# A two-layer block on eight cores: the sparse keys' slot moved ahead of the forgetting values, and their attention made inside the last slot

## What was changed

The slot kk moves ahead of the two fv slots. Jobs of TensorE that stood between slots now stand inside them, as hooks ahead of a given token tile and chunk `(t, c)`: the turning of the query rows inside kk, the FOX scores and the rotation of the keys inside the first fv slot, the turning of the FOX weights and the hidden layer of the compression inside the second, and the FOX products and the scores of CMP, SLC and WIN inside vv. The vv slot and the core's own rows of `x` go to `acc[:, 1, 1]`, not to a ring bank. One landing place for own pieces (P_ATT0) goes away. VectorE and ScalarE do their parts in the new order.

```diff
-    s += [("fk", i) for i in range(2)] + [("kvc",)] + [("fv", i) for i in range(2)] + [("kk",), ("vv",)]
+    s += [("fk", i) for i in range(2)] + [("kvc",), ("kk",)] + [("fv", i) for i in range(2)] + [("vv",)]
...
-LATE = [P_GAIN, P_ATT0, P_X0, P_X1]
+LATE = [P_GAIN, P_X0, P_X1]
...
-            def proj_R(name, key, between=None):
-                b = bank(name).rearrange("p (t n) -> p t n", t=2)
+            def proj_R(name, key, hooks={}):
+                b = (bank(name) if name != ("vv",) else acc[:, 1, 1, :]).rearrange("p (t n) -> p t n", t=2)
...
                     for c in range(KC):
+                        if (t, c) in hooks:
+                            hooks[t, c]()
...
-            proj_R(("fv", 0), ("fv", 0), lambda: merges(0, 2))
+            def query_rows_T():
+                merges(0, 2)
+                for k, name in enumerate((("fqT",), ("nqT",))):
+                    pe.wait_ge(S("nq_rows" if k else "fq_rows"), 1)
+                    done(nc.tensor.transpose(bank(name)[:, 0:P], qrow[:, k, :], ident), name)
+            proj_T(("kk",), ("kk",), X2, query_rows_T)
             merges(2, 4)
-            for k, name in enumerate((("fqT",), ("nqT",))):
-                pe.wait_ge(S("nq_rows" if k else "fq_rows"), 1)
-                done(nc.tensor.transpose(bank(name)[:, 0:P], qrow[:, k, :], ident), name)
...
-            proj_R(("fv", 1), ("fv", 1), lambda: compress(0, 2))
+            def rotate_keys():
+                compress(0, 2)
+                score(FOX)
+                b = bank(("rope",)).rearrange("p (k t) -> p k t", k=2)
+                for k in range(2):
+                    ins = mm(b[:, k, :], K("rot"), kk[:, k, :], start=True, stop=True)
+                done(ins, ("rope",))
+            proj_R(("fv", 0), ("fv", 0), {(1, 0): rotate_keys})
             compress(2, 4)
-            score(FOX)
-            def compressed_hidden():
+            def hidden_rows():
                 merges(4, 6)
-                pe.wait_ge(S("crow_copied"), 1)
+                turn(FOX)
+                pe.wait_ge(S("rows_taken"), 2)
...
-                turn(FOX)
-            proj_T(("kk",), ("kk",), X2, compressed_hidden)
+            proj_R(("fv", 1), ("fv", 1), {(1, 0): hidden_rows, (1, 6): compressed_keys})
...
-            pv(FOX)
...
-            def between_values():
+            def after_decay():
+                pv(FOX)
+                score(CMP)
+            def select_scores():
                 merges(8, 10)
-                taken(pe, ("kk",))
...
-                score(CMP)
-                attended_T(0, of)
-            proj_R(("vv",), ("vv",), between_values)
-            merges(10, 12, True)
-            score(SLC)
-            turn(CMP)
+                score(SLC)
+                turn(CMP)
+            def window_scores():
+                attended_T(0, of)
+                score(WIN)
+                pv(CMP)
+            proj_R(("vv",), ("vv",), {(0, 4): after_decay, (1, 0): select_scores, (1, 4): window_scores})
+            merges(10, 11, True)
+            turn(SLC)
+            merges(11, 12)
+            turn(WIN)
             merges(12, 13)
-            score(WIN)
-            pv(CMP)
-            turn(SLC)
-            merges(13, 14)
             pv(SLC)
-            turn(WIN)
-            merges(14, 15)
             pv(WIN)
-            merges(15, 16)
+            merges(13, 16)
...
             link(tt(q2[:, :, 0:16], qrot[:, 0], qrot[:, 1], ALU.add), "nq_rows")
+            pieces(1)
+            b = got(dve, ("kk",)).rearrange("p (k t) -> p k t", k=2)
+            link(tt(kk, b, rows(b, slice(0, P)), ALU.mult), "bank_taken_dve")
+            link(V.tensor_copy(nqo, got(dve, ("nqT",))[:, 0:P]), "bank_taken_dve")
...
                     link(tt(kw[:, j, at], v, pos.unsqueeze(2).to_broadcast([P, 8, NCMP, 2]), ALU.add), "kw_part")
```

More of the change, by code:

```diff
@@ L114 @@
 NSPARE = 8
-P_XN1, P_XN0, P_GAIN, P_X0, P_X1, P_OH, P_LVL, P_ATT1, P_ATT2, P_ATT0 = range(3 * NR + NSPARE, 3 * NR + NSPARE + 10)
-NPLACE = 3 * NR + NSPARE + 10
+P_XN1, P_XN0, P_GAIN, P_X0, P_X1, P_OH, P_LVL, P_ATT1, P_ATT2 = range(3 * NR + NSPARE, 3 * NR + NSPARE + 9)
+NPLACE = 3 * NR + NSPARE + 9
 EARLY = [P_OH, P_LVL] + list(range(3 * NR, 3 * NR + NSPARE)) + [P_ATT1, P_ATT2, P_XN1, P_XN0]
-LATE = [P_GAIN, P_ATT0, P_X0, P_X1]
-FK, KVC, FV, KK, VV = 0, 4, 6, 10, 12
+LATE = [P_GAIN, P_X0, P_X1]
+FK, KVC, KK, FV, VV = 0, 4, 6, 8, 12
 def second_layer():
@@ L130, in second_layer @@
     order = [("s", FK), ("s", FK + 1)]
-    for k in (FK + 2, FK + 3, KVC, KVC + 1):
+    for k in (FK + 2, FK + 3, KVC, KVC + 1, KK, KK + 1):
         order += [("s", k)] + some(2)
@@ L134, in second_layer @@
         order += some(2) + [("s", k), ("s", k + 1)] + some(2)
-    for k in (KK, KK + 1):
-        order += [("s", k)] + some(2)
     order += some(2) + [("s", VV), ("s", VV + 1)]
@@ L161, in landings @@
     load(LATE[0], ("x_half", 12), first + 5)
-    load(LATE[1], ("x_rstd", 3), first + 7)
-    for at in LATE[2:]:
+    for at in LATE[1:]:
         load(at, ("x_rstd", 3), first + 7)
@@ L168, in landings @@
             at = place[NSPLIT + n]
-            if at not in (P_ATT0, P_ATT1, P_ATT2):
+            if at not in (P_ATT1, P_ATT2):
                 freed.append((at, ("own_used", n + 1)))
@@ L172, in landings @@
             at_split = n
-            if FV <= n < KK:
+            if 6 <= n < 10:
                 freed.append(((first + n) % NR, ("lo_ready", first + n + NR + 1)))
-            if n >= KK:
+            if n >= 10:
                 freed += [(NR * (1 + s) + (first + n) % NR, ("piece_free", first + n + 1)) for s in range(2)]
@@ L183, in landings @@
     groups = {P_GAIN: "xn", P_XN0: "xn", P_XN1: "xn", P_X0: "x", P_X1: "x", P_OH: "const", P_LVL: "const",
-              P_ATT0: "att", P_ATT1: "att", P_ATT2: "att"}
+              P_ATT1: "att", P_ATT2: "att"}
     groups.update({NR + n: f"pair{n % NR}" for n in range(2 * NR)})
@@ L223, in jobs, with job @@
     n = {}
-    def job(name, sem):
+    def job(name, sem, later=0):
         n[sem] = n.get(sem, 0) + 1
-        out.append((name, sem, n[sem]))
+        out.append((name, sem, n[sem] + later))
     def attention(units, u0):
@@ L296, in jobs @@
     norm(4, 1)
-    job(("ownR",), "bank_taken_dve")
     job(("ownT",), "bank_taken_dve")
@@ L305, in jobs @@
     job(("cT",), "bank_taken_dve")
-    job(("fv", 0), "bank_taken_act")
+    job(("kk",), "bank_taken_dve")
     job(("fqT",), "bank_taken_act")
@@ L309, in jobs @@
     job(("cO",), "bank_taken_dve")
-    job(("fv", 1), "bank_taken_act")
+    job(("fv", 0), "bank_taken_act")
     job(("score", FOX), "att_scaled")
-    job(("kk",), "bank_taken_dve")
-    job(("chid",), "bank_taken_act")
+    job(("rope",), "bank_taken_dve")
+    job(("fv", 1), "bank_taken_act", 1)
     job(("turn", FOX), "att_turned")
+    job(("chid",), "bank_taken_act", -1)
     job(("ck2",), "bank_taken_act")
@@ L318, in jobs @@
     job(("pv", FOX), "att_out")
-    job(("vv",), "bank_taken_act")
-    job(("rope",), "bank_taken_dve")
     job(("score", CMP), "att_scaled")
-    job(("ysT", 0), "ysT_ready")
     job(("score", SLC), "att_scaled")
     job(("turn", CMP), "att_turned")
+    job(("ysT", 0), "ysT_ready")
     job(("score", WIN), "att_scaled")
@@ L327, in jobs @@
     job(("turn", SLC), "att_turned")
+    job(("turn", WIN), "att_turned")
     job(("pv", SLC), "att_out")
-    job(("turn", WIN), "att_turned")
     job(("pv", WIN), "att_out")
@@ L528, in build @@
         further += [const[:, CONST["oh"][0] - NFIX:CONST["cosq"][0] - NFIX][:, k * PC:(k + 1) * PC] for k in range(2)]
-        further += [att[:, k * PC:(k + 1) * PC] for k in (1, 2, 0)]
+        further += [att[:, k * PC:(k + 1) * PC] for k in (1, 2)]
         assert len(further) == NPLACE - 3 * NR
@@ L783, in proj_T @@
                 done(ins, name)
-            def proj_R(name, key, between=None):
-                b = bank(name).rearrange("p (t n) -> p t n", t=2)
+            def proj_R(name, key, hooks={}):
+                b = (bank(name) if name != ("vv",) else acc[:, 1, 1, :]).rearrange("p (t n) -> p t n", t=2)
                 (q0, r0), (q1, r1_) = piece(key, 0), piece(key, 1)
                 for t in range(NT):
-                    if t and between:
-                        between()
                     tok = slice(t * P, (t + 1) * P)
                     for c in range(KC):
+                        if (t, c) in hooks:
+                            hooks[t, c]()
                         k = c % 4
@@ L799, in proj_R @@
                                   c == 0, c == KC - 1, q)
-                done(ins, name)
+                if name == ("vv",):
+                    ins.then_inc(S("rows_ready"), 1)
+                else:
+                    done(ins, name)
             def proj_acc(use, keys, src, need=None, hooks={}):
@@ L964, in pv @@
                 elif kind == "slc":
-                    taken(pe, ("vv",))
+                    pe.wait_ge(S("rows_taken"), 3)
```

(62 more changed lines are left out.)

## What the kernel has to compute

```python
def hybrid_mixer(h, w_in, fox_f_bias, cmp_pos, cmp_w1, cmp_w2, w_branch, w_out):
    proj = h @ w_in
    (fq, fk, fv, f_logit, nq, kc, vc, ksl, vsl, kwn, vwn,
     nsa_gate_logit, merge_logit) = split_columns(proj, IN_SPLITS)
    log_f = jax.nn.log_sigmoid(f_logit + fox_f_bias)
    y_fox = fox_attention(heads(fq, 8), heads(fk, 8), heads(fv, 8), log_f)
    q_nsa = apply_partial_rope(heads(nq, 8), cos, sin)
    k_slc = apply_partial_rope(heads(ksl, 2), cos, sin)
    k_win = apply_partial_rope(heads(kwn, 2), cos, sin)
    k_cmp, v_cmp, cmp_end = compress_kv(heads(kc, 2), heads(vc, 2), cmp_pos, cmp_w1, cmp_w2)
    k_cmp = apply_partial_rope(k_cmp, *rope_tables(cmp_end))
    y_nsa = nsa_attention(q_nsa, k_cmp, v_cmp, cmp_end, k_slc, heads(vsl, 2),
                          k_win, heads(vwn, 2), gates)   # compressed, selected, window branch
    g = jax.nn.sigmoid(merge_logit)
    up = jnp.einsum('bsnc,ncd->bsnd', ys, w_branch)
    return jnp.sum(g * up, axis=2) @ w_out

def second_block(x, ...):
    h = x
    h = h + hybrid_mixer(rmsnorm_2(h, norm_mix), ...)
    h = h + peer_ffn(rmsnorm_2(h, norm_ffn), ...)   # 16 experts of 16384 per head and token
    return rmsnorm_2(h, norm_final)
```

## The kernel as it stood

| | |
|---|---|
| median of 3 runs | 673.25 us |
| profiled execution's own time | 673.62 us |
| its span on the slowest core | 671.2 us |
| cores, spans | 665.3 to 671.2 us |
| TensorE busy | 582.9 us, 87% |
| VectorE busy | 424.6 us, 63% |
| ScalarE busy | 326.4 us, 49% |

### One profiled run, no edit

How to read it: one execution, slowest core, us unless ns; L and a number is a source line. 1 busy time by engine, 2 the same in 40 slices (tenths; PEclk the granted TensorE clock), 3 DMA queues, 4 the chain that set the end, 5 groups by cost and what they waited for, 6 DMA issues and landing times.

```text
span 671.2 us, 10859 instructions; the slowest of 8 cores (665.3 to 671.2 us)
## 1 busy us (share of the span) xinstructions
PE 582.9 (87%) x4206; PEld 479.3 (71%) x4206; DVE 424.6 (63%) x794; ACT 326.4 (49%) x587; POOL 37.9 (6%) x52
## 2 busy tenths in 40 slices
PE   2989999999988879999999999799988781777674
PEld 2989999998877779999999888588875441222221
DVE  2668667896587488988888644665633239633433
ACT  4687532485486577556555633655242521211112
POOL 1000000000000000000000000010000003232320
PEclk9989999999989999999999999989988696555555
DMA  8944658315445167988866565268979924999995
GB/s 240 306 138 154 185 163 213 117 64 188 144 134 162 32 187 231 299 286 282 270 208 189 184 196 187 92 221 259 328 259 297 330 95 159 320 343 333 335 344 177
DMA packets 36126, 145.25 MB, mean 216 GB/s; under 512 B 3944, under 2 KB 5224, under 8 KB 31852
## 3 DMA queue, kind: packets, MB, share of 16 engines
q1 hardware_dynamic: 28224, 102.94, 48.0%
q0 software_dynamic: 4752, 33.56, 14.7%
q10 hardware_dynamic: 3100, 8.07, 4.4%
HBM read 144.41 MB, written 1.19 MB: 217 GB/s over the span
## 4 chain that ended last, share of the span: by engine, by line
PE 65%; DMA 14%; DVE 11%; ACT 5%; issue 4%; SPq 0%; DVEq 0%; ACTq 0%; POOLq 0%
PE ring L676 11%; PE ring L679 11%; PE ring L680 11%; DMA sb_experts<-experts,sb_area 10%; PE acc L676 5%; PE acc L680 5%; PE acc L679 5%; DMA sb_raw<-wstream 4%; PE acc L860 3%; PE ring L985 2%; PE ring L1402 1%; PE ring L1046 1%; DVE sb_halves L1979 1%; PE acc L1382 1%; ACT sb_halves L1467 1%
## 5 line engine op out<-in xcount | busy, mean ns | idle before, releaser
L1467 ACT ACTIVATE sb_halves<-sb_raw 128x1024 fp32r<-128x1024 f32 x132 | 137.4, 1060 | 125.2 <-PE ring L676 67.7
L1979 DVE TENSOR_TENSOR sb_halves<-sb_raw,sb_halves 128x1024 fp32r<-128x1024 f32 x132 | 157.5, 1223 | 51.0 <-ACT sb_halves L1467 49.0
L676 PE MATMUL ring<-sb_XH,sb_halves 128*128 128x256 f32 x552 | 159.2, 288 | 2.2 <-DVE sb_halves L1979 2.0
L679 PE MATMUL ring<-sb_XL,sb_halves 128*128 128x256 f32 x552 | 157.6, 285 | 0.0
L680 PE MATMUL ring<-sb_XH,sb_halves 128*128 128x256 f32 x552 | 157.5, 285 | 0.0
L676 PEld LDWEIGHTS ring<-sb_XH,sb_halves 128*128 128x128 f32 x552 | 107.3, 194 | 4.9 <-issue 4.5
L680 PEld LDWEIGHTS ring<-sb_XH,sb_halves 128*128 128x128 f32 x552 | 107.3, 194 | 0.0
L679 PEld LDWEIGHTS ring<-sb_XL,sb_halves 128*128 128x128 f32 x552 | 107.2, 194 | 0.1
L1382 PE MATMUL acc<-sb_xrows,sb_row_hot 64*128 64x512 f32 x64 | 38.5, 705 | 37.1 <-DVE sb_area L2566 32.2
L2566 DVE SCALAR_TENSOR_TENSOR sb_area<-sb_experts,acc 128x1024 f32<-128x1024 f32 x28 | 34.1, 1221 | 45.6 <-DMA sb_experts<-experts,sb_area 43.6
L1382 PEld LDWEIGHTS acc<-sb_xrows,sb_row_hot 64*128 64x128 f32 x64 | 16.1, 309 | 63.4 <-DVE sb_area L2566 42.1
(11 more groups left out here) (410 smaller groups left out, 985.6 us busy)
## 6 DMA issues: line engine op xcount, KB each, us to landing
sb_raw<-wstream SPq DMA_DIRECT2D x132, 512.0 KB, 5.0
sb_area<-wstream SPq DMA_DIRECT2D x45, 512.0 KB, 7.9
sb_whole<-wstream SPq DMA_DIRECT2D x15, 512.0 KB, 7.4
sb_area<-gains ACTq DMA_DIRECT2D x3, 512.0 KB, 6.7
sb_area<-consts SPq DMA_DIRECT2D x1, 1510.0 KB, 21.3
sb_area<-mem ACTq DMA_DIRECT2D x1, 1024.0 KB, 15.3
relvec<-relrow ACTq DMA_DIRECT2D x1, 1024.0 KB
sb_keys<-keys ACTq DMA_DIRECT2D x1, 1024.0 KB, 10.9
```

The costliest lines, as they stand in the source:

```text
L676: ins = mm(out, w[0], x[0], start=first, stop=False)
L679: mm(out, w[0], x[1], start=False, stop=False)
L1467: A(hi[:, r, :], raw[:, r, :], ACT.Copy).then_inc(S("hi_ready"), 1)
L1979: tt(lo[:, r, :], raw[:, r, :], hi[:, r, :].bitcast(F32), ALU.subtract).then_inc(S("lo_ready"), 1)
```

## Forecast, written ahead of the run

TensorE's order was taken to set the pace, its matmuls gapless except at softmax waits: 673.25 - 7.1 (waits) - 2.5 (clock) + 4.0 (query rows) + 1.0 (compression) = 668.7 us, in 8 of 10 cases between 664.5 and 672.5.

## Measured

Change in run time: -1.4%.

The changed kernel takes 662.67 us (median of 4 runs, 662.6 to 663.85), the kernel before 672.77 us beside it: ratio 0.9857, 95% interval 0.9838 to 0.9877. One of the four runs of the kernel before, 687.22 us, was a slow one, with part of the cores at a lower clock; the ratio leaves it out, and against the median of the other three, 672.3 us, the changed kernel takes 9.6 us less. That is outside the predicted range and about twice the predicted gain. The profiled execution took 662.73 us.

What follows compares the result with a forecast made beforehand.

Steps and rivals of the forecast that it cites:

- the clock's term in the sum: Around the window-score and selected-product waits, clock 0.69 over 515 to 524 us; with TensorE full, 2.5 us back.
- The removed waits: 2.04 us ahead of turning the forgetting weights, 2.40 window scores, 2.65 selected products; all fall to about nothing: minus 7.1.
- half a slot or more ahead of their turning: Each score's place after the change, so its vector and scalar steps fit under matmuls of the last slot.
- The new wait at the query rows: Query turning inside the keys' slot: TensorE stands still from 470.9 to 474.9 until VectorE reaches the rows, plus 4.0 us.
- cancel against: Slow clock behind the new query-row wait should offset the one going away behind the old 2.04 us wait.
- The compression's wait: Compression inputs, now made after the keys' eviction, may make it wait another 1 us.
- The weight stream: Behind this stage, it and the expert gathers keep their bytes and only start earlier.
- one landing place fewer: For weights; part of the slow side, with a 7 us cost and waits in the last slot: 675 us.

## Afterwards

### Why the prediction was wrong

The main cause of the gain of 9.6 us is that the scores of the selected and window branches, with the turning and product of the compressed one, now lie inside the last slot, so that TensorE never waits there for a softmax and keeps its full clock. From the first merge pieces to the turning of the merged output the kernel took 65.16 us before and 57.44 after, in the mean of the cores. With that tail alone put back behind the last slot the stretch took 63.79 us, and the whole kernel was only 3.7 us faster than the kernel before, measured on the same chip. So about 6.35 of the 7.7 us hang on the tail's place; its jobs were moved together, and which of them matters most was not separated. The rest of the 7.7 belongs to the other moves together. A second cause, 2.5 to 3.0 us, is the bank of the core's own rows, which the forecast put at nothing. These are the steps that failed: the clock's term in the sum, 2.5 us where 4.8 were measured, and the missing term for the own rows.

**The removed waits had the right size, but one was read wrongly.** Three waits of 2.04, 2.40 and 2.65 us were forecast to go, as softmaxes that weren't ready, and all three are gone. The second one was no such wait. It stood ahead of the selected scores, not the window scores, and TensorE waited there for the ring bank of the last slot of values, which ScalarE emptied from 512.38 to 513.22 us. With the selected and window scores put back behind the slot this wait stayed away, so it didn't hang on their place. What removed it is the slot's move to the accumulation bank, or the compressed branch's exponentials, which now end before the slot does; which of the two stays open. That its 2.40 us came out right was luck. Nor do all scores stand half a slot or more ahead of their turning, as was said: the compressed and window ones stand a quarter of a slot ahead, the window ones 4.9 us on core 5 (510.22 to 515.12), and that was enough.

**The new wait at the query rows had the right size.** A standstill of 4.0 us inside the keys' slot was forecast from VectorE's order, and 2.19 + 1.55 = 3.74 us were measured. The one other place that was tried does not save it: with the query rows turned behind the slot both waits went, a wait of 3.83 us for the keys' eviction came in their place, and the stretch stayed at 57.33 us. The forecast let the lower clock behind this wait cancel against the one behind the old wait of 2.04 us. The old one lasted 3.4 us on six cores and didn't come on two. The new one lasted 3.4 us on three cores, which took 56.7 to 56.8 us for the stretch, and 6.8 us on five, which took 57.8 to 57.9. So it did not quite cancel.

**The compression's wait was too large.** 1.0 us was put in for inputs made late; behind the second slot of values 0.22 us was measured, and nothing ahead of the first layer of the compression. In all, idle time in the stretch fell by 3.12 us on core 5 (8.67 to 5.55), where the forecast's terms give 7.1 - 4.0 - 1.0 = 2.1.

**The clock was the term that was mis-sized.** The forecast gave 2.5 us for it, read from 9 us at a mean clock of 0.69. The lower clock went on behind those 9 us: over the 13.22 us up to the merged output it was 0.67. Stretches of core 5, the kernel before, then the changed one: us, busy PE, PEld, DVE, ACT, POOL, clock, DMA share, GB/s.

```profile
522.37:535.59 13.22, 11.69 (x102) 7.13 (x102) 2.76 (x9) 6.15 (x14) 0.95 (x1) 0.67 1.01 338
```

```profile
514.95:525.22 10.27, 8.72 (x126) 5.24 (x118) 2.76 (x9) 7.42 (x17) 0.95 (x1) 1.00 0.99 336
```

All the time at 0.50 between the first merge pieces and the merged output, in the kernel before:

```profile
493.55:496.96 3.41, 3.41 (x19) 3.41 (x18) 0.00 (x0) 1.45 (x4) 0.00 (x0) 0.50 0.52 162
514.03:517.44 3.41, 3.41 (x15) 1.66 (x15) 1.93 (x5) 1.11 (x5) 0.00 (x0) 0.50 1.01 329
520.85:531.09 10.24, 8.72 (x60) 5.89 (x64) 1.50 (x6) 4.17 (x9) 0.95 (x1) 0.50 1.00 340
```

and in the changed one:

```profile
471.56:478.38 6.82, 5.91 (x29) 5.51 (x33) 2.29 (x7) 1.49 (x3) 0.00 (x0) 0.50 0.74 275
```

The stretch of 10.24 us went on for 7.09 us behind the end of the 9 us that the forecast had read, at 524 us.

TensorE's busy time in the whole stretch fell from 57.10 to 52.30 us with the same 516 matmuls, 4.8 us where 2.5 were forecast. With the tail behind the slot again, waits of 2.6 us brought 6.35 us more time and a clock of 0.66. What a matmul costs at the two levels can be read where the clock was 0.50 in the kernel before (438.8 to 442.2 us on core 5): there the matmuls of 256 columns follow each other every 0.21 to 0.22 us, against 0.12 at full clock just behind. The Trainium skill, TensorE: Matmul & The Clock Gate, in Part 1: The HAM clock gate, states that the array runs at 1.2 GHz after idleness and at 2.4 GHz when busy, and that at the lower level matmuls start every N / 1.2 GHz; for 256 columns that is 213 ns as an estimate from the page, and the trace agrees.

**A term was left out.** The forecast priced nothing ahead of the keys' slots, though the diff also moves the core's own rows of x from a ring bank to the accumulation bank. There they had waited 1.1 to 1.7 us for VectorE to free a bank. The stretch from the turning of x to the turning of these rows fell from 17.40 to 14.57 us. With these rows alone put back into the ring, it took 17.52; with them alone moved in the kernel before, 14.93. So 2.5 to 3.0 us come from here, more than the wait, since the lower clock behind it shortens too (on core 5 from 6.8 to 3.4 us).

**What came against it was small.** The weight stream was forecast to keep pace. It nearly does: the queries of the expert stage now wait for their weights, for example 1.05 us on core 5, which costs 0.6 us in the mean (11.17 to 11.77). With the tail behind the slot this part took 11.17 us again. The forecast had feared for one landing place fewer; no wait for a weight stands between the first merge pieces and the merged output on any core.

Sum over the cores: -2.8 - 7.7 + 0.6 + 0.2 = -9.7 us. The remaining -1.8 lie in the expert stage (110.36 to 108.58), where nothing was changed. The changed kernel took 109.14 there in another execution, and the kernel before with only its own rows moved 109.31; the six traces of the kernels tried, these two among them, lie between 108.25 and 109.31, so the 110.36 is the highest of eight. This part isn't explained by the change, and no more can be said from one trace of each.

### What to carry to other kernels

Where TensorE is the bound, price a wait together with the stretch of lower clock behind it, up to where the clock is back, not up to the next row that was looked at: here 2.6 us of waits were worth 6.35. Put a small job's scores a quarter to half a slot ahead of what needs them, which was enough here, and give a job whose result is long in use, or one that only queues for a ring bank, a bank of its own. Before pricing a wait, read which instruction of the releaser ended it and what that one writes: here a wait taken for a softmax was one for a bank. For a new wait follow the releaser's queue one step further: if that engine is late anyway, moving the job can only move the wait, as it did here in the one place that was tried.

### What the runs showed of the hardware that wasn't expected

Behind a wait of 2.31 us TensorE ran at a mean clock of 0.66 for 13.4 us, although it was busy for 11.85 of them; that stretch is full of small products and of merge pieces of 16 matmuls in about a microsecond. Under the same kind of work without the wait it held 1.00. On the cores that were held at a lower clock (0.81 where the others had 1.00) the same stretches kept their order, 63.1 to 63.3 us changed and 68.7 to 70.4 with the tail behind, so a comparison by stretches survived where the whole time (688.31 to 715.76 us for one kernel) told nothing.
